# Three edits at the norms of a three-block transformer kernel: who sums the squares, when a weight split is made, and which operand the first product waits for

## The diff under test

Three things are changed, all at the seams.

**The squares.** POOL's `square_sum`, the tile SQS and the semaphore `sq_sum` are gone. PE sums all eight tiles of squares itself. For norms 1 to 6 it sums tiles 0 to 3 inside the last unit before the norm (`early_means` through `between` in `unit`; `between` and `norm_at` in `down_unit`) and tiles 4 to 7 in `norm`. In `unit` they stand behind the first output tile (tile 0), the second (1 and 2) and the third (3). In `down_unit` they stand behind output tile 4 (tile 0), 5 (tile 1) and 6 (tiles 2 and 3). Norm 0 sums all eight in `norm`.

**The split of unit 1.** It moves from inside `norm` to directly behind the split of unit 0, ahead of the adds.

**The first unit.** The branch of `unit` that goes WH·XH and WL·XH first is gone: for each tile of X, PE waits for XL (`xin_ready`) and then does the three products of each output tile.

```
-            def square_sum(n):
-
-                if n >= 1:
-                    pool.wait_ge(ssq_ready, n)
-                pool.wait_ge(sq_ready, KT * n + 2)
-                pool.tensor_tensor(SQS[:, :], TMP[:, 0, :], TMP[:, 1, :], ALU.add).then_inc(sq_sum, 1)
-                for j in range(2, 4):
-                    pool.wait_ge(sq_ready, KT * n + j + 1)
-                    pool.wait_ge(sq_sum, 3 * n + j - 1)
-                    pool.tensor_tensor(SQS[:, :], SQS[:, :], TMP[:, j, :], ALU.add).then_inc(sq_sum, 1)
...
-            def norm(n, meanwhile=None):
+            def norm(n):
...
-                if meanwhile is not None:
-                    meanwhile()
                 dve.wait_ge(std_ready, n + 1)
...
                 low(base, 0)
+                low(base, 1)
                 before()
-                norm(2 * layer + 1, lambda: low(base, 1))
+                norm(2 * layer + 1)
...
             low(base, 0)
+            low(base, 1)
             add_down(0)
-            norm(2, lambda: low(U0["qkv_b"], 1))
+            norm(2)
...
             low(base, 0)
+            low(base, 1)
             add_down(1)
-            norm(4, lambda: low(U0["w_in"], 1))
+            norm(4)
...
-                if by_rows is not None and not last:
-                    for q, kt in enumerate(kts):
-                        xh, xl = x_of(kt)
-                        pe.wait_ge(hh_ready, KT * by_rows + kt + 1)
-                        for n, (tau, col) in enumerate(taus):
-                            cols = slice(q * width + col, q * width + col + P)
-                            pe.matmul(M[:, tau, :], WH[:, s, cols], xh, start=first and q == 0 and tau % 2 == 0, stop=False,
-                                      skip_group_check=True)
-                            pe.matmul(M[:, tau, :], WL[:, s, cols], xh, start=False, stop=False, skip_group_check=True)
-                        pe.wait_ge(xin_ready, KT * by_rows + kt + 1)
-                        for n, (tau, col) in enumerate(taus):
-                            cols = slice(q * width + col, q * width + col + P)
-                            mm = pe.matmul(M[:, tau, :], WH[:, s, cols], xl, start=False, stop=False, skip_group_check=True)
-                    mm.then_inc(w_used, 1)
-                    return
...
+            def early_means(n):
+
+                return [lambda: mean_square(n, 0), lambda: [mean_square(n, 1), mean_square(n, 2)], lambda: mean_square(n, 3)]
...
-            def norm(n, blocks=()):
-
-
-                for j in range(4, 6):
-                    mean_square(n, j)
-                pe.wait_ge(sq_sum, 3 * n + 3)
-                token_means(AUX[:, 0, 0:2], SQS, ONES[:, 0:1], False, False)
-                for j in range(6, KT):
+            def norm(n, done=0, blocks=()):
+
+
+                for j in range(done, KT):
                     mean_square(n, j)
...
-                down_unit(base, 10, hidden, range(8), None, False, True)
+                n = 2 * layer + 2
+                down_unit(base, 10, hidden, range(8), None, False, True,
+                          between={4: [0], 5: [1], 6: [2, 3]}, norm_at=n)
...
+                    for j in (between or {}).get(n, []):
+                        mean_square(norm_at, j)
...
-            group(U0["wo_a"], 1, 1)
+            group(U0["wo_a"], 1, 1, between=early_means(1))
...
-            unit(U0["wo_b"], 3, 0, last_rows[1], range(4, 8), heads, False, True)
+            unit(U0["wo_b"], 3, 0, last_rows[1], range(4, 8), heads, False, True, between=early_means(3))
...
-            unit(base, 3, 0, sets[1], range(0, 4), operand, False, True)
+            unit(base, 3, 0, sets[1], range(0, 4), operand, False, True, between=early_means(5))
```

More of the change, by code:

```diff
@@ L216, in build @@
         RSTD = sb("RSTD", [P, 2])
-        SQS = sb("SQS", [P, T])
         IDB = sb("IDB", [P, P], BF16)
@@ L322, in build @@
         a_chain, acc_red, mod_ready, acc_turned, part_ready = (sem(n) for n in ("a_chain", "acc_red", "mod_ready", "acc_turned", "part_ready"))
-        x_ready, sq_ready, sq_sum, ssq_ready, std_ready = (sem(n) for n in ("x_ready", "sq_ready", "sq_sum", "ssq_ready", "std_ready"))
+        x_ready, sq_ready, ssq_ready, std_ready = sem("x_ready"), sem("sq_ready"), sem("ssq_ready"), sem("std_ready")
         rstd_ready, rstd_spread, coef_ready, t_ready = (sem(n) for n in ("rstd_ready", "rstd_spread", "coef_ready", "t_ready"))
@@ L542, in _ @@
             load_rows(pool, LATE_ROWS, late_rows_in)
-            def square_sum(n):
-                if n >= 1:
-                    pool.wait_ge(ssq_ready, n)
-                pool.wait_ge(sq_ready, KT * n + 2)
-                pool.tensor_tensor(SQS[:, :], TMP[:, 0, :], TMP[:, 1, :], ALU.add).then_inc(sq_sum, 1)
-                for j in range(2, 4):
-                    pool.wait_ge(sq_ready, KT * n + j + 1)
-                    pool.wait_ge(sq_sum, 3 * n + j - 1)
-                    pool.tensor_tensor(SQS[:, :], SQS[:, :], TMP[:, j, :], ALU.add).then_inc(sq_sum, 1)
-            for n in range(5):
-                square_sum(n)
             pool.wait_ge(w_used, U0["w_in"])
@@ L565, in _ @@
             pool.dma_start(BV[:, :], a["b_in_2"][0, DA:2 * DA].partition_broadcast(P)).then_inc(mx_in, 16)
-            for n in range(5, 7):
-                square_sum(n)
         @block.scalar
@@ L1541, in mean_square @@
                 pe.wait_ge(sq_ready, KT * n + j + 1)
-                mm = token_means(AUX[:, 0, 0:2], TMP[:, j, :], ONES[:, 0:1], j == 4, j == KT - 1)
+                mm = token_means(AUX[:, 0, 0:2], TMP[:, j, :], ONES[:, 0:1], j == 0, j == KT - 1)
                 if j == KT - 1:
                     mm.then_inc(ssq_ready, 1)
-            def norm(n, blocks=()):
-                for j in range(4, 6):
-                    mean_square(n, j)
-                pe.wait_ge(sq_sum, 3 * n + 3)
-                token_means(AUX[:, 0, 0:2], SQS, ONES[:, 0:1], False, False)
-                for j in range(6, KT):
+            def norm(n, done=0, blocks=()):
+                for j in range(done, KT):
                     mean_square(n, j)
@@ L1579, in feed_forward @@
                 b0, steps = GU_BLOCKS[layer]
-                norm(2 * layer + 1)
+                norm(2 * layer + 1, 4)
                 group(base, 0, 0, 0, 3 * layer + 2)
@@ L1609, in feed_forward, with down_unit @@
                 fold_reduce(3 * layer + 1)
-                down_unit(base, 10, hidden, range(8), None, False, True)
-            def down_unit(base, k, x_of, order, set0_free, first, ending, i=0):
+                n = 2 * layer + 2
+                down_unit(base, 10, hidden, range(8), None, False, True,
+                          between={4: [0], 5: [1], 6: [2, 3]}, norm_at=n)
+            def down_unit(base, k, x_of, order, set0_free, first, ending, i=0, between=None, norm_at=None):
                 s = slot(base, k)
@@ L1870, in project @@
                     value_rows(k, 1, kts, at // 2, at % 2, lower, not lower)
-            norm(2)
+            norm(2, 4)
             group(base, 0, 0, 0, 3)
@@ L1916, in _ @@
             unit(U0["wo_b"], 2, 0, last_rows[0], range(4, 8), heads, False, True, by_rows=4)
-            unit(U0["wo_b"], 3, 0, last_rows[1], range(4, 8), heads, False, True)
+            unit(U0["wo_b"], 3, 0, last_rows[1], range(4, 8), heads, False, True, between=early_means(3))
             feed_forward(1)
             base = U0["w_in"]
-            norm(4)
+            norm(4, 4)
             group(base, 0, 0, 0, 6)
@@ L2006, in _ @@
             unit(base, 2, 0, sets[0], range(0, 4), operand, False, True)
-            unit(base, 3, 0, sets[1], range(0, 4), operand, False, True)
+            unit(base, 3, 0, sets[1], range(0, 4), operand, False, True, between=early_means(5))
             feed_forward(2)
-            norm(6)
+            norm(6, 4)
             for m in range(2):
```

## The program it belongs to

```
h = rmsnorm(x, g1) * (1 + scale1) + shift1
x = x + gate1 * mixer(h @ w_in) @ w_out
h = rmsnorm(x, g2) * (1 + scale2) + shift2
x = x + gate2 * (silu(h @ w_gate) * (h @ w_up)) @ w_down

rmsnorm(x, g) = x * rsqrt(mean(x*x over the 1024 channels) + 1e-6) * g
```

## The kernel as it stood

| | |
|---|---|
| median of the runs | 1076.04 us (1075.63 to 1076.89) |
| the profiled execution, its own time | 1075.63 us |
| its span, first to last instruction | 1073.8 us |
| PE busy | 1006.7 us (94%) |
| VectorE busy | 785.3 us (73%) |
| ScalarE busy | 505.1 us (47%) |
| POOL busy | 32.5 us (3%) |
| mean granted PE clock | 0.948 |

### Profiler output for the unedited kernel

The page is one execution under the profiler, slowest core; times in us unless marked ns, Lnnn a source line. Parts: engine busy times, 40 slices in busy tenths (PEclk is TensorE's granted clock), DMA queues, the critical chain, the costliest instruction groups (busy, mean ns, idle before and its releaser), DMA issues.

```text
span 1073.8 us, 19690 instructions
## 1 busy us (share of the span) xinstructions
PE 1006.7 (94%) x7559; PEld 955.1 (89%) x7559; DVE 785.3 (73%) x1108; ACT 505.1 (47%) x773; POOL 32.5 (3%) x48
## 2 busy tenths in 40 slices
PE   3699889999999999999999999999998999999997
PEld 2696669999999988977899999998887989999997
DVE  6885884898869877675489876987874679876432
ACT  3334753554334454535454443345956554443433
POOL 4000000000000000000100000002000000000000
PEclk9997759899999989999989999998999889999998
DMA  8980458499748968263159974899403439974510
GB/s 301 366 299 15 135 188 266 160 361 327 256 157 315 345 233 312 79 235 119 53 171 361 317 261 159 315 342 302 171 1 96 142 95 363 351 247 156 198 38 40
DMA packets 144414, 232.17 MB, mean 216 GB/s; under 512 B 6250, under 2 KB 75410, under 8 KB 144354
## 3 DMA queue, kind: packets, MB, share of 16 engines
q1 hardware_dynamic: 142993, 228.75, 61.4%
q0 software_dynamic: 1072, 2.05, 0.9%
q10 hardware_dynamic: 288, 0.54, 0.2%
HBM read 230.27 MB, written 1.05 MB: 215 GB/s over the span
## 4 chain that ended last, share of the span: by engine, by line
PE 83%; DVE 8%; ACT 4%; issue 3%; DMA 1%; SPq 0%; DVEq 0%; ACTq 0%
PE M L1440 21%; PE M L1442 21%; PE M L1441 21%; DVE ACC L952 3%; PE AUX L1940 3%; DVE WL L929 2%; PE M L1458 2%; PE M L1460 2%; DMA RAW<-in_ada_w 1%; PE M L1464 1%; ACT WH L581 1%; PE AUX L1784 1%; PE AUX L1565 1%; PE M L1728 1%; PE M L1727 1%
## 5 line engine op out<-in xcount | busy, mean ns | idle before, releaser
L1440 PE MATMUL M<-XH,WH 128*128 128x256 f32 x1424 | 408.5, 287 | 3.5 <-DVE XL L1016 2.3
L1441 PE MATMUL M<-XL,WH 128*128 128x256 f32 x1424 | 404.7, 284 | 0.0
L1442 PE MATMUL M<-XH,WL 128*128 128x256 f32 x1424 | 404.6, 284 | 0.0
L929 DVE TENSOR_TENSOR WL<-RAW,WH 128x2048 fp32r<-128x2048 f32 x136 | 309.3, 2290 | 84.8 <-ACT WH L581 84.7
L581 ACT ACTIVATE WH<-RAW 128x2048 fp32r<-128x2048 f32 x136 | 258.4, 1912 | 233.5 <-PE M L1442 146.7
L1440 PEld LDWEIGHTS M<-XH,WH 128*128 128x128 f32 x1424 | 275.2, 193 | 5.6 <-issue 3.6
L1441 PEld LDWEIGHTS M<-XL,WH 128*128 128x128 f32 x1424 | 275.3, 193 | 0.2
L1442 PEld LDWEIGHTS M<-XH,WL 128*128 128x128 f32 x1424 | 275.1, 193 | 0.0
L952 DVE SCALAR_TENSOR_TENSOR ACC<-ADA,COND,ACC 128x512 f32<-128x512 f32 x266 | 199.8, 751 | 9.5 <-DMA ADA<-in_ada_w 0.3
L1440 PE MATMUL M<-MH,WH 128*128 (+1 forms) x528 | 149.1, 282 | 0.6 <-DVE TMP L1031 0.6
L1441 PE MATMUL M<-ML,WH 128*128 (+1 forms) x528 | 148.6, 281 | 0.0
(11 more groups left out here) (246 smaller groups left out, 1153.8 us busy)
## 6 DMA issues: line engine op xcount, KB each, us to landing
ADA<-in_ada_w SPq DMA_DIRECT2D x68, 1024.0 KB, 6.2
RAW<-in_w_gate SPq DMA_DIRECT2D x44, 512.0 KB, 6.3
RAW<-in_w_up SPq DMA_DIRECT2D x44, 512.0 KB, 7.8
RAW<-in_w_down SPq DMA_DIRECT2D x44, 512.0 KB, 6.1
RAW<-in_w_ffn_in SPq DMA_DIRECT2D x44, 512.0 KB, 5.9
RAW<-in_wqkv_b SPq DMA_DIRECT2D x24, 512.0 KB, 6.1
RAW<-in_w_ffn_out SPq DMA_DIRECT2D x22, 512.0 KB, 4.2
RAW<-in_w_in SPq DMA_DIRECT2D x16, 512.0 KB, 7.6
```

The lines of the kernel that those rows point to most:

```text
L929: dve.tensor_tensor(WL[:, s, :], RAW[:, s, :], WH[:, s, :], ALU.subtract).then_inc(l_ready, 1)
L1440: pe.matmul(out_ap, wh, xh, start=start, stop=False, skip_group_check=True)
L1441: pe.matmul(out_ap, wh, xl, start=False, stop=False, skip_group_check=True)
L1442: return pe.matmul(out_ap, wl, xh, start=False, stop=stop, skip_group_check=True)
```

## Timing with the edit

New time over old: 1.0178, so slower.

The changed kernel took 1092.65 to 1098.68 us in four runs, median 1093.51, against 1076.32 for the kernel before beside it: a ratio of 1.0178, 95% interval [1.0154, 1.0202]. (The ratios in this document come from all executions on record, for the changed kernel ten of 1092.65 to 1099.07 us, so they need not be the quotient of the two medians, here 1.0160.) Forecast were 1094.9 and a range of 1087.5 to 1100.5. Run once more later it gave a median of 1096.58 and a ratio of 1.0177 [1.0159, 1.0195]. The profiled execution took 1092.77 us with a span of 1091.0, which is 17.2 us over the span before.

The account below looks back on a forecast made before the run. The prediction took PE to bound the kernel (busy 1006.7 of 1073.8 us). Terms of +14.4 us without the clock plus 4.5 for the clock made +18.9, forecasting 1094.9 us, with an 8-in-10 range of 1087.5 to 1100.5.

Parts of the forecast that it names:

- The clock: Inside the units before norms 2 and 4: PE falls to 1.2 GHz at one of the two norms, costing 4.5 us.
- Sums inside the unit: Last unit before norms 1 to 6: four tiles' sums (16 records) on PE add 1.79 us a norm, hidden by nothing.
- The reciprocal at T + 2.53: T is the start of the first sum behind the last unit; reciprocal 0.73 us sooner at norms 1-5, 0.09 at 6.
- XL, +0.63 us: First unit behind norms 1 to 5: PE waits for XL and starts 0.63 us later; bounds 0.3 to 0.63.
- Seams 1, 3 and 5: At norms 1, 3 and 5 VectorE has room for the second split; each costs 1.79 - 0.73 + 0.63, together 5.1 us.
- The stall at norms 2 and 4: Inside the last down unit PE's sum of tile 0 waits 2.1 us, as the second split delays VectorE's adds.
- Norm 6: The last norm, which has no split: 1.79 us for sums less 0.09 for the sooner reciprocal, 1.7 us.
- Norm 0: At the first norm the extra sums on PE are hidden behind VectorE's other operations and cost 0.
- both norms lose it: Rival: the clock falls inside the units before both norms 2 and 4; +23.4 us, 1099.4; chance 0.18.
- the stall isn't there: Rival: at norms 2 and 4 VectorE finishes its second split before PE reaches tile 0's sum; +10.2 us, 1086.2; chance 0.05.
- cheap sums: Rival: weight loads of sums inside units slide under products, an insertion costs a fourth of 1.79 us; +10.9, 1087.0; chance 0.05.
- no slowdown: Rival: the clock stays at full speed across all five norms; +0.7 us, 1076.7, no measurable difference; chance 0.04.

Follow-up runs that it names:

- e2: The kernel before with only the sums changed: PE sums all eight tiles, four inside the last unit, POOL's adder gone; median 1088.66 us, ratio 1.0115.
- e10: The changed kernel with unit 0's split moved into VectorE's idle time at norms 2 to 5; median 1088.94 us, ratio 1.0101.
- e7: The changed kernel without sums inside the down units: norms 2, 4 and 6 sum all eight tiles behind them; median 1087.89 us, ratio 1.0101.
- e8: The changed kernel with the removed branch of unit put back (WH x XH and WL x XH first, XL after); median 1092.43 us, ratio 1.0141.
- e4: The kernel before with only unit 1's split moved ahead of the adds; median 1086.67 us, ratio 1.0076.
- e1: The changed kernel with unit 1's split put back between COEF and the reciprocal at all five norms that have one; median 1092.15 us, ratio 1.0129.
- e5: The changed kernel with unit 1's split put back behind COEF at norms 2 and 4 alone; median 1089.74 us, ratio 1.0101.

## Looking back

### Why the prediction was right, point by point

The time and its sign were right, and most terms were. The clock's count and price were not: one was half of what came and the other about twice, and that the two errors cancelled was luck.

- **Sums inside the unit, +1.79 us.** Right: the units grew by 1.77 us at norms 1, 3 and 5 and by 1.80 before norm 6, and the sums alone gave the same (e2). My reading of the 25 ns was too simple: the same section of the Trainium skill's page "TensorE: Matmul & The Clock Gate" calls such figures isolated gaps, which count too little at few columns where each matmul has a weight load of its own. That is the case here, and the 0.11 us a record does not contradict it.
- **The reciprocal at T + 2.53.** Right at norms 1, 3, 5 and 6: T + 2.57. At norms 2 and 4, T + 3.74, since the sums ran at the lower clock (3.41 us for 16 records in place of 2.24).
- **XL, +0.63 us.** Right in size (2.84 us behind the reciprocal in place of 2.21). Alone it cost 2.6 us over five norms, within the bounds.
- **Seams 1, 3 and 5.** Forecast 1.69 each, measured 1.28, 1.04 and 1.06. I took the loss at the lower clock to stay as it was, and it moved: the clock fell 2.2 to 2.4 us behind T in place of 4.0 to 4.7. So the spread ran at the lower clock (1.22 us in place of 0.79 and 0.71, +0.4 to +0.5; the first product came at T + 5.9, not at 5.4), and the clock came back sooner, 3.1 to 3.3 us behind the first product in place of 5.3, 6.0 and 5.7, which brings the products behind it forward by 0.9 to 1.2 us. With both the terms close: at norm 3, 1.77 - 0.70 + 0.63 + 0.52 - 1.18 = 1.04.
- **The stall at norms 2 and 4.** The mechanism was right, and the size too: 2.0 us from start to start (1.85 idle) in place of 2.1. Sums in the unit without VectorE's lateness (e2, e10) and the lateness without the sums (e7) each leave it out; together they make it.
- **The clock.** This step failed. I took one of the two norms to lose it. In all three profiles of kernels with the stall (the change twice and e8) both lost it, six times of six. And I priced a loss at 4.5 us. The seam without it would be 3.8 by my terms, it was 6.16 and 5.72, so a loss cost 2.4 and 1.9 us. It was mis-sized in three places. In the unit the clock fell 2.3 us behind the stall rather than as it ended, with 7 products and 8 records left in place of 18 and 12: 1.6 us in place of 3.1. (At norm 4 of e8, where 18 products were left, the unit took 3.2 us more than the stall and the sums account for.) The +0.4 for the spread was counted though at norm 2 it ran at the lower clock before the change too. And the clock came back 3.3 us behind the first product, in place of 4.2 and 4.8, which I had left out. That it comes back sooner is no rule: at norm 2 of e8 it fell sooner still and came back 5.6 us behind the first product. Two losses at about half the price came to 4.3 where I had 4.5. Had I counted two at my price, the forecast would have been the 1099.4 of the rival, 5.9 us above the median.
- **Norm 6.** 1.70 forecast, 1.76 measured. **Norm 0** cost nothing: its reciprocal comes at 41.75 us in both profiles.
- **The rival "both norms lose it"** is what the profile shows; its time of 1099.4 was reached by no run (1099.07 at most). The rivals "the stall isn't there", "cheap sums" and "no slowdown" had none of their rows.

The sum by seams: forecast 3 x 1.69 + 2 x 3.8 + 1.7 + 4.5 = 18.9, measured 17.2.

### What to carry to other kernels

An instruction that waits costs what stands behind it. With the adds equally late, no sum waited where all eight tiles were summed behind the unit from tile 0 on (e7); PE waited 1.28 us where the sums behind the unit began with tile 4 (e4); and in front of ready products it stood still for nearly 2 us and lost the clock inside the unit with it. Place a reduction inside a busy stream only where its input is there at that point in the worst order of the other engines, and look for work to move in the idle time ahead of a wait (here the wait for the MOD sum) before moving it ahead of something that others wait for. Parts of a change made together should be priced together: here each of two parts covered or exposed the other.

### What the runs showed of the hardware

The price of the lower clock depends on when it falls, not only on whether. At norm 6 it fell 4.2 us behind T in the kernel before, 4.3 in the changed one and 1.2 in e10, which has the changed kernel's instructions there, and that seam was 1.3 us longer than the changed kernel's. In a down unit with sums between its products, a stall of 1.85 us went with the loss of the full clock before the unit's end six times of six (0.3 to 2.3 us behind the stall). With the same sums in the same units and no stall (norms 2 and 4 of e1, e2, e5 and e10) it stayed at 2.4 GHz to the unit's end eight times of eight, as it did over 1.8 us of one-column sums with products on both sides.

The kernel before itself ran from 1075.63 to 1081.89 us over these comparisons, and differences of up to 4.8 us arose ahead of norm 1 in the profiles. A few microseconds at a seam are seen in the lengths of the seams sooner than in the total. Why the stretch ahead of norm 1 varies was not tried.
